# A hybrid decoder layer: weights cast into the ring, down projection by tokens, attention placed over the FFN phase

## The edit

1. The host lays out all weights by units, one contiguous row per partition. In the first tile all units, in the second all, and in the third half of them are cast by GpSimd's DMA straight into the ring; the last cast of a unit is also stored to `wsc` by SyncE, and later tiles load it from there.
2. The down projection takes the hidden activations as the stationary side (128 tokens by 512 channels); `y2T`, its copies and transposes are gone. The first half of the channels is copied to `y2s`, the sum of squares is taken in two halves.
3. Attention, the convolution's buffers and the squares have a region of their own, `rA` (15 KB per partition); the residual tile `xh` has one buffer instead of two.
4. All places are new: period 274.2, attention of the next tile spread over the down projection and FFN phase, and the first two tiles have places of their own.

```diff
-PERIOD = 296.2
+PERIOD = 274.200
+def _how(u):
+    t, n = u
+    kept = 1 + NAMES.index(n) % 2
+    return "cast" if t < kept else "keep" if t == kept else "load"
...
-        xh = [v3(sb(f"xh{i}", NB * D), NB, D) for i in range(2)]
+        xh = v3(sb("xh", NB * D), NB, D)
...
+        rA = sb("rA", 7680, BF16)
-        sc = [v3(at_byte(rN, 2048 * i, 512, F32), 2, 256) for i in range(2)]
-        P = v3(at_byte(rN, 4096, 2048, BF16), 8, 256)
-        PT = [v3(at_byte(rN, 8192 + 2048 * i, 1024, BF16), 8, 128) for i in range(2)]
-        yat = at_byte(rN, 12288, 512, BF16)
-        cvp = [v3(at_byte(rN, 13312 + 4096 * i, 1024, F32), 2, T) for i in range(3)]
-        sqb = [at_byte(rN, 25600 + 1024 * i, 512, BF16) for i in range(3)]
+        sc = [v3(at_byte(rA, 2048 * i, 512, F32), 2, 256) for i in range(2)]
+        P = v3(at_byte(rA, 4096, 2048, BF16), 8, 256)
+        PT = [v3(at_byte(rA, 8192 + 2048 * i, 1024, BF16), 8, 128) for i in range(2)]
+        yat = at_byte(rA, 12288, 512, BF16)
+        cvp = [v3(at_byte(rA, 4096 * i, 1024, F32), 2, T) for i in range(3)]
+        sqb = [at_byte(rA, 12288 + 1024 * i, 512, BF16) for i in range(3)]
-        y2T = v3(at_byte(rF, 0, 4096, F32), KC, T)
+        y2s = v3(at_byte(rF, 0, 2048, F32), NB, 512)
...
-            def dw(t, oc, hf):
...
-                    i = mm(out=p, lhsT=wd[:, f, (oc % 2) * 128:(oc % 2) * 128 + 128], rhs=hidT[:, fc, :], start=fc == 0, stop=fc == NPAIR - 1)
-            def y2(t, b):
...
-                    i = pe.transpose(out=p[:, blk(oc)], in_=y2T[:, oc, blk(b)], identity=ident)
+            def dw(t, hf, c, b):
...
+                    i = mm(out=p, lhsT=hidT[:, fc, blk(b)], rhs=wd[:, f, :], start=fc == 0, stop=fc == NPAIR - 1)
...
-            def cast(names_):
-                for n in names_:
-                    for f, src in unit_src[n]:
-                        pool.dma_start(out=f(wsc[n]), in_=src).then_inc(d_cast[cast_of[n]], 16)
+            def ld(t, n):                                        # on GpSimd: "cast" and "keep"
+                u = UNIT_NO[t, n]
+                if u >= NSLOT:
+                    w.wait_ge(*unit_done(u - NSLOT))
...
+                    if u - NSLOT in kept:
+                        w.wait_ge(*unit_kept(u - NSLOT))
+                pool.dma_start(out=wring[u % NSLOT][:, 0:UNIT_LEN[n]], in_=unit_src(n)).then_inc(d_wc[u % NSLOT], 16)
...
+            def keep(t, n):                                      # on SyncE
+                w.wait_ge(*unit_in(t, n))
+                sp.dma_start(out=wsc[n], in_=slot(t, n)[:, 0:UNIT_LEN[n]]).then_inc(d_st[UNIT_NO[t, n] % NSLOT], 16)
```

More of the change, by code:

```diff
@@ L31 @@
 AHEAD = NSLOT - 1
+DW_FC = (8, 8, 6)
+UNIT_LEN = {"q": 4096, "kvg": 8 * 264, "dq": 4096, "dk": 4096, "dv": 4096, "z": 4096}
+UNIT_LEN.update({f"{m}{i}": 12 * 256 for m in ("ma", "md") for i in range(4)})
+UNIT_LEN.update({f"wo{i}": 4096 for i in range(2)})
+UNIT_LEN.update({f"up{i}": 4096 for i in range(NPAIR // 2)})
+UNIT_LEN.update({f"dn{i}{j}": DW_FC[j] * 512 for i in range(2) for j in range(3)})
+UNIT_AT = {}
+for _n, _l in UNIT_LEN.items():
+    UNIT_AT[_n] = sum(128 * UNIT_LEN[m] for m in UNIT_AT)
+UNIT_ALL = 128 * sum(UNIT_LEN.values())
 def _t5_bucket(dist):
@@ L98, in at, with __init__, take @@
         return self.own[mark].at(mark, n) if mark in self.own else self.both[mark].at(mark, 2 * n + self.j)
+class Banks:
+    def __init__(self, w):
+        self.w = w
+        self.held = {}
+    def take(self, b, *freed):
+        for sem, value in self.held.get(b, ()):
+            self.w.wait_ge(sem, value)
+        self.held[b] = freed
 class Met:
@@ L124, in col4 @@
     return c.unsqueeze(2).to_broadcast([128, 4, 128])
[L128 to L147, removed]
@@ L150, in _x_chain @@
[L150 to L167, removed]
@@ L170, in _attn @@
[L170 to L188, removed]
@@ L191, in _proj @@
[L191 to L204, removed]
@@ L207, in _dn_rounds @@
[L207 to L266, removed]
@@ L368 @@
-po.p2.3=318.91
-    """,
-}
-PLACES = {}
-BANKS = {}
-for _eng, _text in PLACES_OF.items():
-    PLACES[_eng] = {}
-    for _w in _text.split():
-        _name, _x = _w.split("=")
-        _name, _, _b = _name.partition("@")
-        PLACES[_eng][_name] = float(_x)
-        if _b:
-            BANKS[_name] = [int(_c) for _c in _b]
-def _frags(eng, st):
-    k = st[0]
-    if k == "dn":
-        two = {"ACT": lambda p: p == 1 or 5 < p < 16 and p % 4 == 0, "DVE": lambda p: p in (1, 2), "POOL": lambda p: p in (1, 2)}
-        return [st + (i,) for i in range(2 if eng in two and two[eng](st[3]) else 1)]
-    if eng == "ACT":
-        if k == "up":
-            return [st] + ([("ge",) + st[1:3]] if st[3] else [])
-        if k == "at" and st[3] == 3:
-            return [st, ("es",) + st[1:3]]
-    if eng == "DVE":
-        if k in ("pw", "p2"):
-            return [("var", k) + st[1:], ("y", k) + st[1:]]
-        if k == "at" and st[3] == 6:
-            return [("den",) + st[1:3], st]
-        if k == "g":
-            return [st + (0,), st + (1,)]
-    if eng == "POOL":
-        if k in ("pw", "p2"):
-            return [("pr", k) + st[1:], ("po", k) + st[1:]]
-        if k == "up":
-            return [("up",) + st[1:], ("hi",) + st[1:3]] if st[3] else []
-    return [st]
@@ L453, in _orders @@
-def _orders():
-    o = {}
-    for eng in ("PE", "ACT", "DVE", "POOL", "SP"):
-        l = []
-        for i, st in enumerate(SCHED):
-            for j, f in enumerate(_frags(eng, st)):
-                if _runs(eng, f):
-                    l.append((_place(eng, f), i, j, f))
-        o[eng] = [x[3] for x in sorted(l, key=lambda x: x[:3])]
-    return o
-KINDS = {
[5 rows of a table removed]
-}
-def _runs(eng, f):
-    if eng == "SP":
-        return f[0] in ("xn", "xl", "out") or bool(_units_of(f))
-    if f[0] not in KINDS[eng].split():
-        return False
-    return f[0] in ("ada", "adal", "e8", "cs", "bias", "wc", "gw", "zh", "zd", "zf") or f[0] in ("xA", "xB", "xT") and f[1] == 0 or _key(f)[0] in PLACES[eng]
+cd=-415.105 adal.3=-411.147 xA.0=-345.741 xA.1=-317.781 xA.2=-270.812 xA.3=-266.985 cvS.0=-211.531 cvS.1=-204.490 cvS.2=-194.357 cvS.3=-189.940 cvS.4=-185.335
@@ new lines @@
+1:dw.1.0.2@5=536.336 1:dw.1.0.3@7=537.993 1:dw.1.1.0=540.674 1:dw.1.1.1=541.792 1:dw.1.1.2=545.221 1:dw.1.1.3=546.029 1:dw.1.2.0=547.256 1:dw.1.2.1=552.315
+1:dw.1.2.2=556.326 1:dw.1.2.3=556.751
+    """,
+    "ACT": """
+0:v.0=-538.519 0:xA.3=-495.329 0:v.1=-495.123 1:xA.0=-478.194 0:xB.0=-429.827 0:xA.1=-398.270 0:xA.0=-390.908 0:xT.0.0=-358.598 0:g=-340.619 0:cvP.0=-319.818
+0:xA.2=-318.309 0:k=-299.786 0:cvP.1=-292.301 0:q.0=-277.659 0:cvP.2=-275.805 0:cvS.0=-274.244 0:cvP.3=-269.793 0:q.1=-257.720 0:cvS.1=-251.827 0:cvS.2=-239.782
@@ new lines, with _words, _frag @@
+1:po.p2.1=558.326 1:pr.p2.3=561.305 1:po.p2.2=574.725 1:po.p2.3=600.711
+    """,
+}
+def _words(text):
+    out = {}
+    for word in text.split():
+        name, _, x = word.partition("=")
+        name, _, b = name.partition("@")
+        out[name] = float(x), [int(c) for c in b]
+    return out
+def _frag(name, t):
+    k, *a = name.split(".")
+    if k in ("pr", "po", "var", "y"):
+        return (k, a[0], t, int(a[1]))
+    if k in ("ada", "adal"):
+        return k, int(a[0])
+    if k == "gw":
+        return k, int(a[0]), t // NT
+    return (k, t) + tuple(int(x) for x in a)
@@ new lines @@
+AT = {}
+BANK = {("ada", v): (4, 5, 6) for v in range(2)}
+for _eng in PLACES_OF:
+    AT[_eng] = {}
+    _steady, _head = _words(PLACES_OF[_eng]), _words(HEAD_OF[_eng])
+    for _name, (_x, _b) in _steady.items():
+        for _t in range(0, 1 if _name[:3] == "ada" else NTILES, NT if _name[:2] == "gw" else 1):
+            _x1, _b1 = _head.get(f"{_t}:{_name}", (_x + _t * PERIOD, _b))
+            AT[_eng][_frag(_name, _t)] = _x1
+            if _b1:
+                BANK[_frag(_name, _t)] = _b1[0] if len(_b1) == 1 else tuple(_b1)
@@ L499, in _units_of, with _add_setup @@
     if k == "dw":
-        return [(t, f"dn{st[2] // 2}{st[3]}")]
+        return [(t, f"dn{st[2]}{st[3]}")]
     return []
-ORDER = _orders()
+def _add_setup():
+    pe, act, dve, pool = AT["PE"], AT["ACT"], AT["DVE"], AT["POOL"]
+    first = -1e6
+    for v in range(2):
+        pe["ada", v] = dve["ada", v] = first + 1e-3 * v
+    act["ada", 0] = first
+    for at in (pe, act, dve):
+        at["e8",] = first - 1
+    pe["bias",] = pe["cvP", 0, 0] - 0.05
+    dve["bias",] = dve["cvP", 0, 0] - 0.05
+    dve["wc",] = first + 1
+    for at in (pe, act, dve):
+        for n, b in (("xA", range(4)), ("xB", range(4))):
+            for i in b:
+                if (n, 0, i) in at:
+                    at[n, 0, i] = first + 2 + (3 if i > 1 else 0) + (1 if n == "xB" else 0) + 0.1 * i
+        for hf in range(2):
+            for k in range(4):
+                if ("xT", 0, hf, k) in at:
+                    at["xT", 0, hf, k] = first + 4 + 3 * hf + 0.1 * k
+    for i in range(4):
```

(176 more changed lines are left out.)

651 lines of the change are left out of this document (409 added, 242 removed), and 5 rows, old and new, of the table KINDS.

## What the kernel has to compute

```
u = rms_norm(x, w1) * (1 + sc1) + sh1                  # x: (16, 2048, 1024); sc, sh, g from c @ ada_w
q,k,v, qkv_dn, z, beta, a, gate_a, gate_d = split(u @ w_in)          # w_in: 1024 x 4872
y_attn = sliding_window_gqa(q, k, v)                   # 8 heads of 64, 2 kv heads, window 128
y_dn   = gated_deltanet(silu(conv4(qkv_dn)), z, beta, a)             # 4 heads of 128
merged = sigmoid(gate_a) * (y_attn @ w_a) + sigmoid(gate_d) * (y_dn @ w_d)
h = x + g1 * rms_norm(merged @ w_out, w2)
u = rms_norm(h, w3) * (1 + sc2) + sh2
gate, val = split(conv3(u @ w_up))                     # w_up: 1024 x 5632
out = h + g2 * rms_norm((gelu(gate) * val) @ w_down, w4)             # w_down: 2816 x 1024
```

## Where the time went without the edit

| what | before |
|---|---|
| time, median of 3 runs | 2698.11 us |
| profiled execution: its own time, and its span (cores 2692.0 to 2695.4) | the slowest core is its time, 2695.4 us |
| busy share PE, DVE, ACT, POOL | 84%, 62%, 54%, 47% |
| mean granted TensorE clock, die 0 and die 1 | 0.912, 0.913 |
| moved by hardware queue q1 | 304.13 MB, 34.3% of 16 engines |
| HBM read and written | 375.43 MB, 48.26 MB |

### Its profile

One profiled execution on the slowest core, in us unless ns is written; L12 is line 12 of the kernel. 1 busy time (PEld: TensorE's weight loads), 2 busy tenths in 40 slices (PEclk: granted clock), 3 DMA queues, 4 the chain that ended last, 5 costly groups with the idle time before them and its releaser, 6 DMA issues.

```text
span 2695.4 us, 48579 instructions; the slowest of 8 cores (2692.0 to 2695.4 us)
## 1 busy us (share of the span) xinstructions
...
## 2 busy tenths in 40 slices
PE   3545597999969997999979997999969997999697
...
POOL 2234425672267334672267334672267434672372
PEclk8767798999989998999979998899989999899899
DMA  9999999735413362235413362225513362224242
GB/s 132 163 149 159 154 192 176 145 108 170 157 56 124 116 207 95 95 112 177 150 64 124 118 198 95 95 94 171 175 48 132 106 207 106 79 97 147 94 140 87
DMA packets 133096, 351.29 MB, mean 130 GB/s; under 512 B 17731, under 2 KB 84460, under 8 KB 114412
## 3 DMA queue, kind: packets, MB, share of 16 engines
q1 hardware_dynamic: 56908, 304.13, 34.3%
q0 software_dynamic: 75936, 44.06, 15.5%
...
HBM read 375.43 MB, written 48.26 MB: 157 GB/s over the span
## 4 chain that ended last, share of the span: by engine, by line
PE 67%; DVE 13%; issue 7%; ACT 4%; POOL 4%; DMA 2%; another core or an unknown queue 2%; DVEq 1%; POOLq 0%; ACTq 0%; SPq 0%
PE ps L919 33%; PE ps L1172 10%; PE ps L1148 3%; DVE rN L1609 2%; DVE nm L1613 2%; PE ps L959 2%; PE ps L1121 2%; PE ps L1135 2%; DMA rH<-ada_w 2%; PE ps L909 1%; PE ps L1067 1%; PE ps L901 1%; PE ps L1071 1%; PE ps L1057 1%
## 5 line engine op out<-in xcount | busy, mean ns | idle before, releaser
L919 PE MATMUL ps<-uT,wr 128*128 128x512 bf16 x4928 | 1136.8, 382 | 39.6 <-DVE rF L1754 12.5
L919 PEld LDWEIGHTS ps<-uT,wr 128*128 128x128 bf16 x4928 | 473.0, 98 | 569.3 <-issue 62.6
L1172 PE MATMUL ps<-rH,wr 128*128 128x512 bf16 x1408 | 322.0, 381 | 21.8 <-POOL rH L1959 21.8
L1967 POOL TENSOR_TENSOR rF<-rF 128x511 f32<-128x511 f32 x176 | 223.4, 1270 | 159.5 <-DVE rF L1757 143.0
L1576 DVE SCALAR_TENSOR_TENSOR rN<-ps,vec,rN 128x509 f32<-128x509 f32 (+2 forms) x288 | 212.6, 747 | 61.2 <-ACT hdn L1295 41.1
L1959 POOL TENSOR_TENSOR rH<-rF 128x512 bf16<-128x512 f32 x176 | 223.3, 1271 | 56.4 <-ACT rF L1428 41.0
L1172 PEld LDWEIGHTS ps<-rH,wr 128*128 128x128 bf16 x1408 | 135.2, 98 | 174.7 <-issue 28.6
L1870 POOL TENSOR_TENSOR rN<-dqk 128x512 bf16<-128x512 bf16 x64 | 65.7, 1038 | 272.4 <-ACT dqk L1299 211.8
L1953 POOL TENSOR_TENSOR xh<-xh,rH 128x1024 f32<-128x1024 f32 x64 | 150.5, 2353 | 61.2 <-DVE rH L1741 50.4
L1946 POOL TENSOR_TENSOR por<-por,half 128x1 f32<-128x1 f32 x64 | 35.2, 553 | 297.5 <-DVE por L1732 297.4
L1749 DVE SCALAR_TENSOR_TENSOR rF<-ps,vec,rF 128x511 f32<-128x511 f32 x176 | 131.0, 744 | 67.3 <-ACT hff L1415 67.0
...
## 6 DMA issues: line engine op xcount, KB each, us to landing
...
```

The lines of the kernel that those rows point to most:

```text
L919: i = mm(out=p, lhsT=wu[:, kc, c0:c0 + 128], rhs=uT[t % 2][:, kc, :], start=kc == 0, stop=kc == KC - 1)
L1172: i = mm(out=p, lhsT=wd[:, f, (oc % 2) * 128:(oc % 2) * 128 + 128], rhs=hidT[:, fc, :], start=fc == 0, stop=fc == NPAIR - 1)
L1967: tt(out=acc, in0=acc, in1=fft[pr % 2][:, 1:T], op=ALU.add).then_inc(*G_up.up("v"))
```

## Expected

The prediction took TensorE to bound the steady tiles, the casting queue mattering only at the start. From 2698 us it took 154 for seven tiles and 30 for the start: about 2515 us, range 2440 to 2605.

## Measured

Faster: a run takes 3.5% less time than it did.

The changed kernel takes 2603.5 us where the kernel before takes 2697.0: ratio 0.965, 95% interval 0.9635 to 0.9664. It is faster by 3.5%, where 2515 us (6.8%) were forecast. Ratios leave out executions in which one die ran at a visibly lower clock.

A forecast was written before the change was run, and what follows sets the result against it.

The forecast's parts named there:

- TensorE bounds the steady tiles: Steady tiles: a tile takes 303 us, TensorE busy 90% of it, 273 us of matmul and 30 us of gaps.
- The transposes of the down projection's result are 4.2 us of a tile: Down projection: dropping the transposes of its result saves 4.2 us per tile, from 16.7 us in four tiles.
- 18 of 30 us of gaps go: Steady tiles: with attention among FFN matmuls, 18 of TensorE's 30 us of gaps per tile go away.
- Seven tiles win: Tiles after the start: 22 us less per tile (281 instead of 303), over seven tiles 154 us.
- The cast loads as a risk of 130 us: First FFN phases: if long rows don't help, casts (1 MB in 10 us, its matmuls 7) stall 130 us: about 2645.
- The start saves 30 us: Start of the kernel: weights skip the DRAM round trip before first use and rows are long, saving 30 us.
- The largest term: Seven tiles at 22 us less each, gaps and transposes together: 154 us.

## Afterwards

### Why the prediction was right in direction and too large

The main cause of the measured outcome: attention of the next tile was spread among the FFN matmuls of the current one, so that a steady tile (one of tiles 3 to 6; they are numbered 0 to 7, and each is timed from the last down-projection matmul of the tile before it to its own) takes 287.9 us instead of 303.8. With attention alone moved back ahead of the FFN, a steady tile took 300.7 us and the kernel 0.990 of the time before, instead of 0.965. That is 12.8 of the 15.9 us. With the transposes alone given back, a steady tile took 3.4 us more. The two add up to 16.2, about the whole; but part of the 12.8 is a wait of 7 us per tile on VectorE (the delta rule's query-key product) that the kernel before did not have, so the sum bears out the sizes only roughly.

The second cause is the start, 53 us up to the last down matmul of the first tile, as much as attention's 12.8 us in each of four tiles (51). No run separates what it comes from.

**TensorE bounds the steady tiles: held.** It is busy 93% of a steady tile after (268.6 of 287.5 us on the slowest core), and 3.4 of 4.2 us of added transposes lengthened the tile. The matmuls of 512 columns follow each other at 216 ns in long bursts (eight in 1.73 us, in a stretch with a granted clock of 1.00, the 2.4 GHz level). The Trainium skill, "TensorE: Matmul & The Clock Gate", section "Back-to-back issue gap", gives about 216 ns for that size at the full clock as the gap of an isolated matmul, and about 131 ns for a stream of weight loads and matmuls. Here the stream itself ran at 216 ns, and the measurement decides.

**The transposes of the down projection's result are 4.2 us of a tile: held,** 3.4 us measured when as many were given back.

**18 of 30 us of gaps go: this step was too large.** The gaps went from 29.5 to 18.9 us, so 10.6 were won, not 18. I added up the longest named waits and took nearly all of them away. What went is what TensorE waited for ScalarE and GpSimd, 10.4 us per tile before and 0.1 after; what it waited for VectorE stayed at 18.6 and 18.5. The wait for the normalized attention output did fall from 9 to 1.6 us per tile and the first down matmul's from 3 to none. But the row sums of squares and the score matmuls now wait for VectorE 3.2 and 2.5 us per tile, and a dozen others up to 2 us each: the wait on VectorE moved to other matmuls.

**Seven tiles win: this step failed.** The steady gain of 16 us came in tiles 3 to 6, and partly (9 us) in tile 2. Tile 7 has no next tile whose attention could be spread over its FFN: its last stretch went from 216 to 220 us, and holds more of that tile's own delta rule than before (961 TensorE instructions instead of 925, though 32 transposes are gone). Tile 1 lost 22 us. So tiles 1 to 7 won 46 us where the forecast had 154.

**The cast loads as a risk of 130 us: real, but about 28 us.** The rate was the term that was mis-sized. I took 10 us of the DMA engines for a 1 MB unit from the kernel before, against 7 us of matmuls; now 90.49 MB took 20.6% of the span, so 6.2 us. By that sum nothing would stall, and the casts cost time all the same, so the sum was wrong too. With the old short rows and nothing else changed it was 8.1 us, a mean that still holds 12.6 MB of weights whose rows stayed long, so rows explain at least half of the difference in rate. They cost 23 us in the first three tiles (the kernel took 0.969 of the time before, which by itself isn't clear of 0.965). With all casts in tile 0, tile 1 fell from 328.5 to 309.8 us. With the casts of tiles 1 and 2 put back but no stores there, it was 324.2, and the kernel 1.1% slower than with all casts in tile 0 (ratios to before 0.9665 and 0.9562), which is some 28 us by the slowest core and 25 by the medians of the cores. With the same units loaded in bfloat16 by GpSimd, tile 1 took 316.2. Of the 14 us in tile 1, 8 go with the bytes and 6 with GpSimd issuing the loads.

**The start saves 30 us: too small,** it was 53 at the last down matmul of tile 0 (633.2 to 580.2). TensorE was busy 193 us of the first 300 instead of 142, with a granted clock of 0.81 instead of 0.72 and a DMA share of 0.62 instead of 1.08. Up to that down matmul its waits fell from 199 to 146 us: those for DMA from 27.5 to 6.4, those for GpSimd from 23.7 to 2.2, the others by 10. Long rows are worth about 4 of the 53, and casting and storing everything in tile 0 would cost 19; what remains, loading straight into the ring against the first tiles' own places, was not separated.

The sum: 53 at the start and 63 in tiles 3 to 6, 9 in tile 2, less 22 in tile 1 and 4 in tile 7, is 99 us by the medians of cores, and 93 by the slowest core. I had 30 + 154.

**Where luck helped.** The range went up to 2605 us, and the 2603.5 measured lie within it by 1.5 us. The largest term came out at less than a third of its size, and it is the start, where 23 us more were won than forecast, that kept the total inside.

**What stays open.** Tile 1 takes 310 us, 22 more than a steady tile, even when it only loads. Its TensorE is busy 8 to 10 us more and idle 12 us more than in a steady one. The places written for the first two tiles differ there; giving tile 1 the steady places was not tried. The residual tile has one buffer instead of two, and a store of the output from it (11 us) stands in tile 1's chain of waits; giving the second buffer back was not tried either.
